# Phase zero of a hybrid attention layer in groups of four units of one kind, where it was two

## The chip, the cores and the metric

The kernel runs on all eight cores of one Trainium2 chip. Four groups of 64 tokens and two halves of the output columns make the eight shares; no core talks to another. The metric is the device time of the slowest core in microseconds: 1002.38 us, the median of two runs (1002.31 and 1002.45).

## The reference

One decoder layer on 256 tokens of width 2048, in float32. Two token mixers work side by side: a latent attention with 16 heads (MLA) and a sparse attention with 16 heads in four groups (NSA: a compressed, a selected and a window branch). They are joined by gates, and a SwiGLU network follows.

```
xn = rmsnorm(x);  proj = xn @ w_in                  # 2048 x 12144
cq, ckv, kr, q_nsa, kc, vc, ks, vs, kw, vw, g_nsa, g_merge = split(proj)
y_mla = attention(cq @ w_uq, ckv @ w_uk, ckv @ w_uv) @ w_proj_mla
y_nsa = (g0 * compressed + g1 * selected + g2 * window) @ w_proj_nsa
h = x + (sig(g_merge0) * y_mla + sig(g_merge1) * y_nsa) @ w_out
out = h + (silu(rmsnorm(h) @ w_gate) * (rmsnorm(h) @ w_up)) @ w_down
```

What matters here is the first line, the combined projection. Its columns are of two kinds. Keys, values and the kv latents are needed of all 256 tokens; queries, the query latents and the gates only of a core's own 64 tokens.

## The kernel before

**Units.** Every product with a weight is cut into tiles (`Tile`), up to 512 output columns wide, and a tile into units of mostly two chunks of 128 rows (`per_unit` 2). A unit is one transfer of weights (384 to 512 KB in phase zero), and the work on it. `schedule()` lists all 620 units in one order; SyncE issues the transfers in that order (L852), and TensorE, ScalarE, VectorE and GpSimd each walk the same list with their own part of every step. Queues are in order: an engine that waits in one step holds up all its later ones.

**Two kinds in phase zero.** A *kv* unit (left operand `x`, 256 tokens in two halves) is split first: ScalarE writes the rounded weights into `whi` (`split_hi`, up to `AHEAD` = 6 units ahead of the list, and as far as the five places of the `whi` ring allow), VectorE the rest into `wlo` (`split_lo`), and TensorE does three matmuls per chunk and half, 12 in all (L1549 to L1551). An *own* unit (left operand `xs`, 64 tokens) is multiplied as it landed, one float32 matmul per chunk (L1559; the profile shows two records for each, four per unit). There are 10 kv tiles (80 units: values, kv latents, NSA keys, compressed keys and values) and 17 own tiles (136 units: eight of queries, the query latents, eight of gates).

**The order of phase zero.** The first 8 kv units come first (`EARLY` = (8, 0)), the last 12 own units last (`COVER` = 12). The rest of both kinds is cut into groups by `in_groups`, and `weave` puts the groups into one list: the track with the lowest share done, (at + 0.5) / length, goes next. `joined` makes units of them again.

**Steps tied to units.** A tile is emptied after its last unit, and what follows from it is put into the list a fixed number of units later: the turn of the kv latents (`turn_lat_kv`, transposes on TensorE at L1531) stands 6 units behind its tile, fed by `lat_ms` at 2 and `lat_scale` at 4 on VectorE and GpSimd; the turn of the query latents (`turn_lat_q`) 7 units behind its own.

**Buffers.** The weights land in rooms of 8, 2 and 3 units of 512 KB in phase zero (`sc.rooms`, filled by `places`: the cells that come free first). The transfer of a unit waits until the last unit that held its cells has been used, which is 10 to 16 units back in the list. Phase one (MLA heads and the compression network, `mla` and `cmp_units`) follows, then the output projections, `w_out` and the feed-forward network, where all weights go to own tokens alone.

Of the kernel before, what the change touches and what calls it, by code (L numbers as in the profile page):

```python
# [180 lines left out]
def weave(*tracks):  # L181

    out, at = [], [0] * len(tracks)
    while any(a < len(t) for a, t in zip(at, tracks)):
        k = min((k for k in range(len(tracks)) if at[k] < len(tracks[k])), key=lambda k: (at[k] + 0.5) / len(tracks[k]))
        out.append(tracks[k][at[k]])
        at[k] += 1
    return out
# [15 lines left out]
def in_groups(units, n=2):  # L204

    return [units[k:k + n] for k in range(0, len(units), n)]


def joined(groups):

    return [u for g in groups for u in g]
# [167 lines left out]
def schedule():  # L379
# [67 lines left out]
    kv_units = [u for t in kv for u in t.units]  # L447
    own_units = [u for t in own for u in t.units]
    own_last = own_units[-1]
    (kv0, own0), n0 = EARLY, len(own_units) - COVER  # L450
    phase0 = weave(kv_units[:kv0], own_units[:own0])
    phase0 += joined(weave(in_groups(kv_units[kv0:]), in_groups(own_units[own0:n0]))) + own_units[n0:]


    flats = {}
# [172 lines left out]

def build(nc, A, out):
    sc = schedule()  # L630
    LOADS, _, _ = transfers(sc)
    with ExitStack() as ctx:
# [1182 lines left out]
```

How the kernel before makes its waits and increments, by code:

```python
        @block.sync  # L834
        def _(sp):
            def x_piece(q):
                sp.dma_start(x_raw[:, quarter(q), :], A["xT"][:, quarter(q), :]).then_inc(x_in[q], 16)
            sp.dma_start(gcols[:], A["gcols"]).then_inc(gcols_in, 16)
            for load, mine, off in LOADS:
                for u in load.units:
                    if u.pos < X_PIECES:
                        x_piece(u.pos)
                    if u.pos == CONSTS_AT:
                        for dst, src in consts:
                            sp.dma_start(dst, src).then_inc(const_in, 16)
                for step, signal in sc.load_place[load][2]:
                    sp.wait_ge(sem[signal], step.at[signal])
                src = A["w_half" if mine else "w_shared"][off:off + P * size(load)].rearrange("(p n) -> p n", p=P)
                sp.dma_start(load_dst(load), src).then_inc(loaded[load.n % SLOTS], 16)
            for s in sc.walk("sp"):
                if s.kind == "done_down":
                    c = slice(s["n"] * N, (s["n"] + 1) * N)
                    sp.wait_ge(sem["free_dve"], s.past(s, "free_dve"))
                    sp.dma_start(out[:, c], h[:, c]).then_inc(stored, 16)
            sp.wait_ge(stored, 16 * (OUT_COLS // N))
# [7 lines left out]
            def split_hi(s, u):  # L866
                if u["opens"]:
                    act.wait_ge(loaded[u["load"].n % SLOTS], 16 * (u["load"].n // SLOTS + 1))
                before = sc.hi_place[u][1]
                if before:
```

## Time and profile before

| | us |
|---|---|
| median of the runs | 1002.38 |
| the profiled execution, its own time | 1000.36 |
| its span on the slowest core (core 2) | 998.6 |
| spans of the eight cores | 994.5 to 998.6 |
| TensorE busy | 858.5 (86%) |
| VectorE, ScalarE, GpSimd busy | 279.9, 252.7, 87.7 |
| DMA moved | 314.11 MB, mean 315 GB/s |

The table gives busy time of each engine in the span of the slowest core. Engines overlap, so the rows don't add up. The span is the time from the first to the last instruction of that core; the execution's own time includes what lies around it.

### The profile page before, as it was taken

The numbers are of one execution on the slowest core, as the hardware profiler recorded it, in microseconds if no ns is written. First come the engines' busy times: TensorE is split into PE (matmuls) and PEld (weight loads), VectorE is DVE, ScalarE is ACT, GpSimd is POOL, SyncE is SP. The second block draws the span as 40 slices with busy tenths as digits, with TensorE's granted clock in tenths as the row PEclk, the third lists the DMA queues.
The fourth block names the chain that finished last, engine by engine and source line by source line (L and its number), as shares of the span: only waits on it lengthen the run. The fifth ranks groups of instructions, "written<-read, shape, count | busy, mean of one in ns | idle before, by whom it ended". The sixth has DMA issues, their size and how long they took to land.

```text
span 998.6 us, 11032 instructions; the slowest of 8 cores (994.5 to 998.6 us)
## 1 busy us (share of the span) xinstructions
PE 858.5 (86%) x4142; PEld 413.9 (41%) x4142; DVE 279.9 (28%) x556; ACT 252.7 (25%) x553; POOL 87.7 (9%) x185
## 2 busy tenths in 40 slices
PE   5999999989999999999999999866666667676666
PEld 4666677756666456666444443211111111111111
DVE  5334444243232344555433312211111111010000
ACT  7323334333243334433223311100000000000000
POOL 2100021411000512223100000000000000000000
PEclk9999999999999999999999999999999999999999
DMA  9999999999999999989999999999999999999996
GB/s 259 295 310 324 319 305 299 310 324 327 322 336 326 324 327 301 301 247 281 318 327 325 322 324 332 326 325 332 324 332 322 336 318 338 321 334 328 326 331 207
DMA packets 91663, 314.11 MB, mean 315 GB/s; under 512 B 10335, under 2 KB 10591, under 8 KB 91547
## 3 DMA queue, kind: packets, MB, share of 16 engines
q1 hardware_dynamic: 91531, 312.89, 97.5%
q10 hardware_dynamic: 80, 0.52, 0.2%
q8 instruction: 33, 0.54, 0.2%
q14 instruction: 19, 0.16, 0.1%
HBM read 313.11 MB, written 0.26 MB: 314 GB/s over the span
## 4 chain that ended last, share of the span: by engine, by line
PE 53%; DMA 43%; ACT 1%; DVE 1%; SPq 1%; issue 0%; DVEq 0%
PE ps L1559 22%; DMA more_raw<-w_half 20%; DMA raw<-w_half 9%; DMA whi_raw<-w_half 8%; PE ps L1549 8%; PE ps L1550 7%; PE ps L1551 7%; PE ps L1672 4%; PE ps L1531 3%; DMA raw<-w_shared 3%; DMA more_raw<-w_shared 3%; PE ps L1707 2%; DMA x_raw<-xT 1%; PE ps L1615 0%; ACT whi L864 0%
## 5 line engine op out<-in xcount | busy, mean ns | idle before, releaser
L1559 PE MATMUL ps<-more_raw,hS 128*64 128x512 f32 x432 | 117.8, 624 | 56.5 <-DMA more_raw<-w_half 55.5
L1549 PE MATMUL ps<-whi,xT_hi 128*128 128x384 f32 (+2 forms) x320 | 121.0, 378 | 13.0 <-DVE wlo L1107 11.5
L1551 PE MATMUL ps<-whi,xT_lo 128*128 128x384 f32 (+2 forms) x320 | 116.5, 364 | 0.0
L864 ACT ACTIVATE tmp<-ps 64x512 f32<-64x512 f32 (+2 forms) x71 | 33.2, 468 | 293.1 <-PE ps L1559 292.3
L1107 DVE TENSOR_TENSOR wlo<-raw,whi 128x1024 fp32r<-128x1024 f32 (+2 forms) x62 | 69.8, 1126 | 89.6 <-ACT whi L864 89.2
L864 ACT ACTIVATE whi<-raw 128x1024 fp32r<-128x1024 f32 (+2 forms) x62 | 60.0, 970 | 97.6 <-DMA raw<-w_shared 97.0
L1559 PEld LDWEIGHTS ps<-more_raw,hS 128*64 128x64 f32 x432 | 21.9, 135 | 147.1 <-DMA more_raw<-w_half 125.7
L1549 PEld LDWEIGHTS ps<-whi,xT_hi 128*128 128x128 f32 x320 | 60.6, 189 | 44.3 <-issue 30.5
L1550 PE MATMUL ps<-wlo,xT_hi 128*128 128x512 f32 (+2 forms) x212 | 78.6, 371 | 0.0
L1559 PE MATMUL ps<-raw,xS 128*64 128x512 f32 (+2 forms) x344 | 75.5, 557 | 0.0
L1551 PEld LDWEIGHTS ps<-whi,xT_lo 128*128 128x128 f32 x320 | 60.7, 190 | 6.4
L1559 PE MATMUL ps<-raw,hS 128*64 128x512 f32 x152 | 41.2, 619 | 18.0 <-DMA raw<-w_half 17.9
L1107 DVE TENSOR_TENSOR more_wlo<-more_raw,whi 128x768 fp32r<-128x768 f32 (+2 forms) x34 | 36.6, 1081 | 66.3 <-ACT whi L864 66.1
L864 ACT ACTIVATE whi<-more_raw 128x768 fp32r<-128x768 f32 (+2 forms) x34 | 32.0, 945 | 65.0 <-DMA more_raw<-w_shared 64.7
L1559 PE MATMUL ps<-more_raw,xS 128*64 128x512 f32 (+2 forms) x200 | 45.1, 555 | 0.0
L1559 PE MATMUL ps<-whi_raw,hS 128*64 128x512 f32 x120 | 32.4, 616 | 13.4 <-DMA whi_raw<-w_half 13.1
L1550 PEld LDWEIGHTS ps<-wlo,xT_hi 128*128 128x128 f32 x212 | 40.6, 191 | 4.5
L1370 DVE TENSOR_TENSOR ff_g<-ps,tmp 64x512 f32<-64x512 f32 x11 | 7.5, 683 | 123.4 <-ACT tmp L864 123.4
L1377 DVE TENSOR_TENSOR tmp<-ps,tmp 64x512 f32<-64x512 f32 x11 | 7.5, 683 | 117.4 <-ACT tmp L864 117.4
L1549 PE MATMUL ps<-whi,ckvT_hi 128*128 128x256 f32 x128 | 37.9, 296 | 1.9 <-DVE wlo L1107 1.9
L1550 PE MATMUL ps<-more_wlo,xT_hi 128*128 128x384 f32 (+2 forms) x108 | 38.2, 354 | 0.0
L1559 PEld LDWEIGHTS ps<-raw,xS 128*64 128x64 f32 x344 | 22.6, 137 | 35.7 <-issue 35.6
(256 smaller groups left out, 1060.4 us busy)
## 6 DMA issues: line engine op xcount, KB each, us to landing
more_raw<-w_half SPq DMA_DIRECT2D x152, 512.0 KB, 19.3
raw<-w_shared SPq DMA_DIRECT2D x128, 512.0 KB, 11.1
more_raw<-w_shared SPq DMA_DIRECT2D x93, 512.0 KB, 11.6
raw<-w_half SPq DMA_DIRECT2D x54, 512.0 KB, 19.3
raw<-w_shared SPq DMA_DIRECT2D x66, 384.0 KB, 11.2
whi_raw<-w_half SPq DMA_DIRECT2D x45, 512.0 KB, 19.1
more_raw<-w_shared SPq DMA_DIRECT2D x46, 384.0 KB, 11.0
whi_raw<-w_shared SPq DMA_DIRECT2D x15, 512.0 KB, 14.1
```

Source lines behind the costliest of these rows:

```text
L864: return nc.scalar.activation(dst, src, ACT.Copy, **kw)
L1107: nc.vector.tensor_tensor(raw_of(u, wlo), raw_of(u, raw), hi_of(u).bitcast(F32), ALU.subtract).then_inc(sem["lo"], 1)
L1370: nc.vector.tensor_tensor(ff_g[:, s["n"] % 2, :], ps[s["tile"].banks[0]][TOP, :], tmp[TOP, s["tmp"], :], ALU.add).then_inc(sem["free_dve"], 1)
L1377: nc.vector.tensor_tensor(u, ps[s["tile"].banks[0]][TOP, :], u, ALU.add)
L1531: return nc.tensor.transpose(dst, src, ident[0:rows, 0:rows])
L1549: nc.tensor.matmul(dst, x_hi, w_hi, start=first and not (shared and t), stop=False, skip_group_check=shared)
L1550: nc.tensor.matmul(dst, x_hi, w_lo, start=False, stop=False, skip_group_check=shared)
L1551: ins = nc.tensor.matmul(dst, x_lo, w_hi, start=False, stop=last, skip_group_check=shared)
L1559: ins = nc.tensor.matmul(dst, x, w_hi, start=c0 + c < 2, stop=c0 + c >= tile.chunks - 2, skip_group_check=True)
L1672: return nc.tensor.matmul(dst, l, r, skip_group_check=True, **kw)
L1707: return nc.tensor.matmul(dst, l, r, skip_group_check=True, **kw)
```

## The change

The groups of both kinds hold four units and no longer two. `in_groups` takes the size as its second argument, with 2 as its default; it is called elsewhere for phase one, which stays as it was.

```
-    phase0 += joined(weave(in_groups(kv_units[kv0:]), in_groups(own_units[own0:n0]))) + own_units[n0:]
+    phase0 += joined(weave(in_groups(kv_units[kv0:], 4), in_groups(own_units[own0:n0], 4))) + own_units[n0:]
```

By the rule of the weave the list of phase zero begins thus (K a kv unit, O an own one):

```
before  KKKKKKKK OO KK OOOO KK OO KK OOOO KK OOOO KK OO KK OOOO ...  KK OO + 12 O
after   KKKKKKKK OOOO KKKK OOOOOOOO KKKK OOOO KKKK OOOOOOOO KKKK ...  KKKK OOOO + 12 O
```

## Rows read from the trace of the kernel before

**Rows 1.** The page: the span, busy times, and two rows of its 40 slices.
```profile
span 998.6 us, 11032 instructions; the slowest of 8 cores (994.5 to 998.6 us)
...
PE 858.5 (86%) x4142; PEld 413.9 (41%) x4142; DVE 279.9 (28%) x556; ACT 252.7 (25%) x553; POOL 87.7 (9%) x185
...
PE   5999999989999999999999999866666667676666
...
DMA  9999999999999999989999999999999999999996
```

**Rows 2.** Table by stretch: its us, engines' busy us, granted clock, DMA share, GB/s.
```profile
25.00:100.00 75.00, 73.52 (x362) 48.56 (x362) 29.42 (x54) 25.47 (x34) 4.09 (x6) 1.00 1.00 310
100.00:150.00 50.00, 48.76 (x254) 35.36 (x254) 24.26 (x52) 19.00 (x34) 6.31 (x9) 1.00 0.99 312
150.00:175.00 25.00, 25.00 (x140) 17.97 (x141) 10.63 (x22) 10.62 (x22) 4.75 (x8) 1.00 0.96 297
175.00:200.00 25.00, 25.00 (x132) 17.53 (x132) 6.26 (x12) 8.49 (x23) 10.80 (x19) 1.00 1.00 312
200.00:325.00 125.00, 121.89 (x584) 78.55 (x582) 40.52 (x50) 42.27 (x65) 8.09 (x15) 0.99 1.00 327
325.00:375.00 50.00, 46.25 (x258) 24.86 (x256) 17.85 (x32) 17.10 (x41) 18.25 (x25) 0.97 1.00 325
375.00:475.00 100.00, 99.50 (x656) 63.48 (x653) 52.22 (x123) 41.08 (x126) 26.70 (x78) 1.00 0.94 281
...
618.00:990.00 372.00, 260.06 (x1010) 54.19 (x1008) 38.85 (x62) 31.29 (x64) 0.55 (x1) 1.00 1.00 326
```

**Rows 3.** Waits of TensorE from 30 to 320 us: us in total, times, longest.
```profile
PE ps L1531 <- DVE lat_q L1165: 2.8, 1, 2.8
PE ps L1549 <- DVE more_wlo L1107: 1.5, 1, 1.5
PE ps L1531 <- DVE lat_kv L1162: 1.2, 1, 1.2
```

**Rows 4.** Timeline at the end of phase zero: start, us, instruction, idle before it.
```profile
338.93 1.06 ACT L864 ACTIVATE whi<-raw 128x1024 fp32r<-128x1024 f32 x1 [5.61 <-DMA raw<-w_shared]
...
341.39 0.36 PE L1549 MATMUL ps<-whi,ckvT_hi 128*128 128x256 f32 x1 [1.94 <-DVE wlo L1107]
```

**Rows 5.** Timeline of TensorE over changes of kind (L1559 own, others kv).
```profile
121.41 2.80 PE L1559 MATMUL ps<-more_raw,xS 128*64 128x384 f32 x16
...
250.03 1.94 PE L1559 MATMUL ps<-raw,xS 128*64 128x512 f32 x8
251.90 0.44 PE L1549 MATMUL ps<-whi,xT_hi 128*128 128x384 f32 x1
252.18 0.34 PE L1550 MATMUL ps<-wlo,xT_hi 128*128 128x384 f32 x1
...
256.00 0.33 PE L1551 MATMUL ps<-whi,xT_lo 128*128 128x384 f32 x1
256.27 1.08 PE L1559 MATMUL ps<-raw,xS 128*64 128x512 f32 x4
...
259.85 0.45 PE L1549 MATMUL ps<-whi,xT_hi 128*128 128x384 f32 x1
```

**Rows 6.** Timeline of the kv latents, from their last matmul to their transposes.
```profile
104.18 0.39 PE L1551 MATMUL ps<-whi,xT_lo 128*128 128x512 f32 x1
...
106.32 1.25 ACT L864 ACTIVATE lat_kv<-ps,rx 128x512 f32<-128x512 f32 x2
...
112.18 1.41 DVE L1162 SCALAR_TENSOR_TENSOR lat_kv<-lat_kv,rs_lat,g_lat 128x512 f32<-128x512 f32 x2
...
113.64 0.66 PE L1531 MATMUL ps<-tables,lat_kv 128*128 128x128 f32 x4 [1.24 <-DVE lat_kv L1162]
```

**Rows 7.** DMA issues, median us to landing: 155 to 175 us, then 200 to 300.
```profile
more_raw<-w_shared SPq DMA_DIRECT2D x3, 432.0 KB, 5.8
...
raw<-w_shared SPq DMA_DIRECT2D x32, 512.0 KB, 10.9
```

## The prediction

> **What bounds the kernel now.** I read the page first, then a table by stretch, then TensorE's own waits. The page [rows 1] seems to show two full engines: TensorE is busy for 86% of the span, and the sixteen DMA engines show a 9 in all but two of the 40 slices. The reader should see in the slices that TensorE's row falls to 6 and 7 behind 60% of the span while the DMA row stays full: the last 380 us are a pure stream of weights. The table by stretch [rows 2] sorts the rest. From 200 to 325 us the DMA engines are busy for 1.00 of the time at 327 GB/s, and from 618 to 990 us, where TensorE is only 70% busy and so can't be what holds them up, they do 1.00 at 326 GB/s. The first stretch therefore runs at the speed of the stream already, though TensorE is full there too (121.89 of 125 us). The only places behind the start where the DMA engines were not full are 100 to 150 us (0.99, so 0.5 us idle), 150 to 175 us (0.96, 1.0 us idle) and 375 to 475 us (0.94, 6.0 us idle). Only those could give time back: a stream that never idles can't be shortened by reordering it, since its bytes are the same.
>
> TensorE's waits between 30 and 320 us [rows 3] are three, 5.5 us together, and none is for a DMA. So in phase zero the two resources are matched within a few per cent, and a store of landed units lies between them. That store is spent at the end of phase zero: at 338.93 us ScalarE had idled 5.61 us for a weight transfer, and TensorE then idled 1.94 us for the unit split from it [rows 4]. From there on TensorE follows the stream.
>
> **The change, part by part.**
>
> *Order.* 72 units of the kv kind are left behind the first 8, and 124 of the own kind ahead of the last 12. Both divide by four: 18 and 31 groups in place of 36 and 62. The rule of the weave (lowest share done goes first) puts one or two own groups between two kv groups, so a kv run is now always 4 units long and an own run 4 or 8 (2 or 4 before). The bytes, the widths, every matmul, every transfer (one issue for each unit on SyncE's queue) and every extra step stay; steps tied to a unit by a count of units move with it. No step is added, so no engine gets work.
>
> *Fewer changes of kind on TensorE.* The timeline [rows 5] has one full round: two own units start at 250.03, the kv pair at 251.90, the next four own units at 256.27, the next kv pair at 259.85 us. Two own units took 1.87 us and four took 3.58 us, so one own unit costs 0.855 us and the run has 0.16 us on top. Within the kv pair 22 steps lie between 252.18 and 256.00 us, 0.174 us each; its 24 matmuls took 4.37 us where 24 x 0.174 = 4.17, so 0.20 us on top. A round costs 0.36 us. Rounds fall from 36 to 18: 18 x 0.36 = 6.5 us of TensorE time, spread over the 290 us of [rows 3], so about 2.2 us of it between 100 and 200 us.
>
> *The turn of the kv latents.* It stands 6 units behind the last unit of its tile. Today that tile's last matmul starts at 104.18, ScalarE empties it at 106.32, VectorE scales at 112.18 and the transposes start at 113.64 us after a wait of 1.24 us [rows 6]: 9.5 us in all. VectorE's scaling stands behind the splits of units that land meanwhile, and that stays so. In the new order 8 own units follow this tile, so TensorE arrives after 6 own units of 384 columns; four of them took 2.80 us at 121.41 us [rows 5], so six take 4.2 us. With the chain unchanged TensorE would wait 9.5 - 4.2 = 5.3 us, 4.1 us more; if the chain shortens because two kv splits fewer are ahead of it (1 to 3 us), it is 1 to 3 us more. I take the row's +4 us. Covered while transfers in flight last: the median from issue to landing is 10 to 11 us [rows 7], so the stream goes on.
>
> *The turn of the query latents*, 7 units behind its tile, now has 4 kv units in its 7 instead of 2; a kv unit takes about 2.1 us against 0.855, so TensorE comes about 2.5 us later and the wait of 2.8 us [rows 3] mostly goes. This lies in the stretch at 1.00, where TensorE's time isn't the bound.
>
> *Sum.* TensorE: -6.5 + 4 - 2.5 = -5 us over phase zero, but it is worth time only where it removes idle time of the stream: at most the 1.5 us between 100 and 200 us [rows 2], and there the latents' stall comes first (+4 us at about 108 us against about 1.6 us won by then), so that the saving hardly gets there: I take -0.5 us, bounds -1.5 and 0. Behind 200 us the saving turns into a longer wait for data at the end of phase zero, where TensorE waits already [rows 4]; phase one starts when its weights are there, so its own 6.0 us of idle stream stay. Against this stand longer swings. A kv run of four takes 2 x 4.37 - 0.20 = 8.5 us and frees four buffers; in that time the stream at 326 GB/s moves 2.8 MB, some seven units of 384 KB. The transfers in flight cover that while they hold 5 us of work and more, as the medians of 10 us and more say; only the lowest median, 5.8 us at 155 to 175 us [rows 7], is near it. I take +0.5 us, bounds 0 and the price of the slower rival below. The sum is 0: the profiled execution took 1000.36 us for a span of 998.6 us, and the 1.8 us around it don't change. The median of the runs shown is 2.0 us above that execution, so I forecast **1002.4 us**, no change.
>
> The limit of the stream itself can be doubted. The rows show 326 to 327 GB/s at full engines [rows 2]. The Trainium skill (DMA: Bandwidth & Descriptors, Specifications) puts the limit of a core with its neighbour streaming too at about 358 GB/s; by that the stream would have 9% in hand and all of TensorE's saving would count. No stretch in these rows comes near that figure, so the sum goes by the rows.
>
> **Rivals.**
>
> *Faster: TensorE's time counts in full.* For it speaks that TensorE had no wait for a DMA in 290 us [rows 3] and that units lay landed for some us before use. Against it: full DMA engines at the rate of the pure stream, and the wait at the end of phase zero. Price: 6.5 + 2.5 - 4 = 5 us, so 997.4 us. Chance 0.13.
>
> *Slower: the kv runs drain the stream.* While four kv units are worked on, buffers come free every 2.1 us or more and the transfers in flight run out; then sixteen engines idle until the own run frees buffers in a rush. It decides where the work in flight at the start of a kv run is under about 5 us, and the latents' stall brings the stretch of 110 to 175 us closer to it, since a late TensorE holds buffers longer. The nearest row is 375 to 475 us, where TensorE holds the stream back and the share is 0.94. At that share from 30 to 200 us, 0.05 x 170 = 8 us are lost: 1010 us; 0.06 x 125 = 8 us more, if it held to 325 us, make the far bound. Against it: issue to landing of 10 us and more. Chance 0.17.
> TensorE's clock would add to this: the stretch at 325 to 375 us, with the wait of 1.94 us in it, was granted 0.97 of the higher level of 2.4 GHz, that is 0.03 x 50 = 1.5 us lost, and a longer stall for the latents could bring one more such fall to the level of 1.2 GHz. The Trainium skill (TensorE: Matmul & The Clock Gate, HAM oscillation) says that idle gaps in TensorE's work bring the lower clock; the rows agree, and the price of one fall is the row's.
>
> That the change does nothing is excluded by the order: runs of 4 and 8 must appear in the trace.
>
> **Numbers.** No change 0.65 (about 1000 to 1004.5 us), the faster rival 0.13, the slower 0.17, something unseen 0.05. The range goes from 997.5 to 1009 us: below it half of the faster rival, above it half of the slower. A difference within 2% (20 us) is about what a measurement of this kernel can't tell from no change; none of the prices reaches it. Faster by over 2%: 0.01, within: 0.96, slower: 0.03.
>
> **What would show it.** TensorE's timeline should have 16 own matmul records (4 units) in about 3.5 us and half as many changes of kind; its wait for the scaled kv latents should grow from 1.2 to about 5 us and that for the query latents shrink under 1 us. The share of the DMA engines should stay at 0.99 to 1.00 from 25 to 150 us and from 175 to 375 us, and TensorE should wait more for data at 325 to 375 us. If the end of phase zero comes 5 us earlier and the stream's rate at 200 to 325 us rises above 330 GB/s, the faster rival is right; if the share falls to 0.95 or under between 36 and 325 us, the slower one. A changed share at 375 to 475 us would show a reach into phase one that I left out.

## The result, and the profile after

The changed kernel takes 1007.45 us (median of 12 runs), the kernel before 1001.5 us (11 runs) beside it; the ratio is 1.008, with a 95% interval of 1.0044 to 1.0116. Five of the twelve runs, 1015.06 to 1024.21 us, have two cores at a clock of 0.96 to 0.97, and three of them are in that ratio; the other seven, 1004.92 to 1007.6 us, lie 4.8 us or 0.5% over the kernel before. A second pair, in which the kernel before takes 994.01 us, gave 1.0051 [1.0032, 1.0069]. The change costs about 5 us. The forecast was 1002.4 us and no change, so it was wrong; the measured time lies in its range and within 2% of the kernel before.

The page of the changed kernel: span and busy times, TensorE's and the DMA engines' busy share in 40 slices, and the GB/s of each.

```profile
span 1001.3 us, 11032 instructions; the slowest of 8 cores (992.7 to 1001.3 us)
PE 856.3 (86%) x4142; PEld 417.7 (42%) x4142; DVE 278.2 (28%) x556; ACT 251.9 (25%) x553; POOL 89.7 (9%) x185
...
PE   5979999999999899999999999866667766667766
...
DMA  9999979999999999979999999999999999999996
GB/s 260 294 302 286 312 235 322 321 328 329 324 328 316 316 337 317 324 218 320 301 339 318 329 322 329 331 323 336 325 334 319 335 326 330 324 332 324 336 322 223
```

Instructions are as many as before [rows 1]. The sixth slice, 125 to 150 us, has fallen to 7 tenths and 235 GB/s. (The other low slice, at 425 to 450 us, has its like before, in the 0.94 of [rows 2].) The table by stretch, on the same core (4, where [rows 2] show core 2), answers to [rows 2]:

```profile
25.00:100.00 75.00, 69.64 (x335) 46.59 (x334) 28.88 (x55) 25.04 (x33) 3.02 (x6) 0.95 0.99 294
100.00:150.00 50.00, 46.48 (x238) 33.47 (x238) 19.48 (x43) 17.05 (x32) 4.42 (x6) 1.00 0.89 274
150.00:175.00 25.00, 25.00 (x145) 18.05 (x143) 9.01 (x18) 8.97 (x21) 3.85 (x6) 1.00 0.99 321
175.00:200.00 25.00, 25.00 (x138) 19.30 (x136) 10.04 (x21) 9.07 (x24) 12.38 (x24) 1.00 0.99 321
200.00:325.00 125.00, 118.74 (x590) 80.87 (x587) 41.26 (x51) 42.56 (x64) 10.87 (x15) 1.00 1.00 325
325.00:375.00 50.00, 45.64 (x256) 24.98 (x255) 14.32 (x24) 15.87 (x37) 17.88 (x25) 0.97 0.98 326
375.00:475.00 100.00, 99.53 (x648) 61.76 (x648) 53.98 (x127) 43.82 (x131) 24.58 (x75) 1.00 0.94 295
```

The loss lies between 75 and 150 us. From 200 to 375 us the rows are those of before within 2 GB/s, and TensorE needs 3.15 us less for 200 to 325 us (118.74, not 121.89). That is the slowest core of each; as means of the eight cores it is 1.6 us less, and 2.6 in the second pair. Before 100 us the granted clock fell to 0.95, and from 100 to 150 us the DMA engines did 0.89 at 274 GB/s where they had done 0.99 at 312. Summed over the stretches from 25 to 200 us, with each rate the mean of eight cores, the kernel before moved 53.8 MB per core and the changed one 52.15 MB; 1.65 MB at 326 GB/s are 5.1 us. The second pair lacks 1.52 MB, 4.7 us, where its time grew by 0.51%, 5 us. The whole loss of that pair is stream time lost before 200 us. In the first pair the last weight of phase zero landed 4.4 us later (mean of the cores), near the 4.8 us above; the two profiled executions, at 1003.17 and 1000.36 us, are themselves only 2.8 us apart.

TensorE's waits from 30 to 320 us answer to [rows 3]: us in total, times, longest.

```profile
PE ps L1549 <- DVE wlo L1107: 9.0, 5, 3.4
PE ps L1531 <- DVE lat_kv L1162: 2.5, 1, 2.5
PE ps L1559 <- DMA more_raw<-w_shared: 2.0, 2, 1.6
PE ps L1549 <- DVE more_wlo L1107: 1.5, 1, 1.5
PE ps L1559 <- DMA raw<-w_shared: 0.2, 1, 0.2
```

They came to 5.5 us and are 15.2 us. The wait for the query latents is gone, as forecast. The one for the kv latents has doubled on the slowest core; six of the eight cores had none before, and all eight have 2.4 to 2.5 us now, so that it grew by 2.2 us as a mean. The largest part is waits for a transfer and for a split; 6.3 us of it lie behind 200 us, where TensorE has time to spare, and 5.4 ahead of 100 us. TensorE's timeline (start, us, instruction, idle before it) shows where the longest stands:

```profile
58.73 0.87 PE L1559 MATMUL ps<-more_raw,xS 128*64 128x384 f32 x4 [1.65 <-DMA more_raw<-w_shared]
59.94 0.87 PE L1559 MATMUL ps<-more_raw,xS 128*64 128x384 f32 x4 [0.34 <-DMA more_raw<-w_shared]
64.18 0.79 PE L1549 MATMUL ps<-whi,xT_hi 128*128 128x512 f32 x1 [3.37 <-DVE wlo L1107]
64.77 0.63 PE L1550 MATMUL ps<-wlo,xT_hi 128*128 128x512 f32 x1
...
68.61 0.62 PE L1550 MATMUL ps<-wlo,xT_hi 128*128 128x512 f32 x1
...
69.54 0.39 PE L1550 MATMUL ps<-wlo,xT_hi 128*128 128x512 f32 x1
```

The new order puts eight own units ahead of the second kv run. They are cheap for TensorE, so it catches up with the stream, waits 1.65 and 0.34 us for transfers, then 3.37 us for a kv unit that must also be split first. This place was not free of waits before: from 30 to 100 us the cores then waited 1.5 to 5.1 us, 2.9 as a mean, and now 1.9 to 5.8, 4.2 as a mean. Behind this stall the granted clock is at the lower level of 1.2 GHz: the same matmul takes 0.63 us to 68.61 us, and 0.39 us at 69.54. Six of the eight cores had such a fall between 30 and 100 us before; all eight have it now. The 32nd unit, which in both orders ends the same 16 kv and 16 own units, is used 2.6 us later than before (mean of the cores).

The kv latents answer to [rows 6]; lines of TensorE, ScalarE and VectorE in order of time:

```profile
108.19 0.39 PE L1551 MATMUL ps<-whi,xT_lo 128*128 128x512 f32 x1
...
108.62 1.27 ACT L864 ACTIVATE lat_kv<-ps,rx 128x512 f32<-128x512 f32 x2 [10.68 <-PE ps L1551]
...
113.59 1.41 DVE L1162 SCALAR_TENSOR_TENSOR lat_kv<-lat_kv,rs_lat,g_lat 128x512 f32<-128x512 f32 x2
...
115.06 0.66 PE L1531 MATMUL ps<-tables,lat_kv 128*128 128x128 f32 x4 [2.45 <-DVE lat_kv L1162]
```

From the tile's last matmul to the transposes 6.9 us pass, 9.5 before. TensorE fills 4.4 of them, with its last kv matmul and six own units, and waits 2.45 us. That is followed, 10 us later, by this (the changed kernel in 5 us, columns as in [rows 2]):

```profile
110.00:115.00 5.00, 2.60 (x18) 0.86 (x12) 4.81 (x10) 3.24 (x4) 1.50 (x1) 1.00 0.99 299
115.00:120.00 5.00, 4.95 (x27) 3.24 (x28) 4.55 (x10) 2.67 (x5) 0.00 (x0) 1.00 1.00 315
120.00:125.00 5.00, 5.00 (x26) 4.55 (x25) 3.14 (x4) 2.03 (x3) 0.00 (x0) 1.00 0.91 314
125.00:130.00 5.00, 5.00 (x29) 3.42 (x29) 1.30 (x2) 0.95 (x1) 0.00 (x0) 1.00 0.44 153
130.00:135.00 5.00, 5.00 (x28) 4.08 (x25) 0.00 (x0) 0.00 (x0) 0.00 (x0) 1.00 0.93 286
135.00:140.00 5.00, 5.00 (x26) 4.57 (x25) 0.00 (x0) 0.00 (x0) 0.00 (x0) 1.00 0.85 267
140.00:145.00 5.00, 5.00 (x32) 2.34 (x32) 0.83 (x7) 4.21 (x14) 0.91 (x2) 1.00 0.74 202
```

From 120 to 145 us TensorE is full at the full clock and waits for nothing, while the DMA engines fall to 0.44 and 0.74. VectorE and ScalarE run nothing from 130 to 140 us. The next instruction of ScalarE shows what it stands at, the emptying of a tile that TensorE hasn't finished:

```profile
140.79 0.31 ACT L864 ACTIVATE kr<-ps,rx 128x64 f32<-128x64 f32 x1 [14.23 <-PE ps L1551]
```

The queue that issues the transfers waits for TensorE too (120 to 145 us: us in total, times, longest), 20.9 of the 25 us where it was 17.2 before:

```profile
SPq L852 <- PE ps L1551: 17.2, 8, 2.3
SPq L852 <- PE ps L1559: 3.7, 7, 1.3
```

So TensorE sets the pace here, late, and the units that it hasn't used yet hold the buffers that the stream needs. The transfers in flight, which I had counted on as cover, were few. DMA issues from 120 to 145 us, median us to landing, changed kernel:

```profile
raw<-w_shared SPq DMA_DIRECT2D x13, 384.0 KB, 6.2
more_raw<-w_shared SPq DMA_DIRECT2D x5, 384.0 KB, 5.1
```

and the kernel before, same stretch:

```profile
raw<-w_shared SPq DMA_DIRECT2D x11, 384.0 KB, 9.7
more_raw<-w_shared SPq DMA_DIRECT2D x9, 384.0 KB, 8.4
```

### The profile page after: what moved, and what is told of

Its sections match the earlier page's. It is cut to its first block, busy times and chain, and to the rows that moved or that the text cites. A ratio compares the mean times of both kernels' runs of the same rounds, so it can differ in the third digit from the quotient of the medians.

```text
span 1001.3 us, 11032 instructions; the slowest of 8 cores (992.7 to 1001.3 us)
## 1 busy us (share of the span) xinstructions
PE 859.9 (86%) x4142; PEld 420.6 (42%) x4142; DVE 278.8 (28%) x556; ACT 252.1 (25%) x553; POOL 87.3 (9%) x185
## 4 chain that ended last, share of the span: by engine, by line
PE 54%; DMA 42%; DVE 1%; ACT 1%; issue 1%; SPq 0%; DVEq 0%; ACTq 0%
PE ps L1559 23%; DMA more_raw<-w_half 17%; DMA raw<-w_half 11%; PE ps L1549 7%; DMA raw<-w_shared 7%; PE ps L1551 7%; PE ps L1550 7%; DMA whi_raw<-w_half 6%; PE ps L1672 4%; PE ps L1531 4%; PE ps L1707 2%; DMA more_raw<-w_shared 2%; DVE wlo L1107 1%; PE ps L1615 0%; ACT whi L864 0%
## 5 line engine op out<-in xcount | busy, mean ns | idle before, releaser
L1559 PE MATMUL ps<-more_raw,hS 128*64 128x512 f32 x440 | 119.9, 625 | 53.3 <-DMA more_raw<-w_half 52.5
L1107 DVE TENSOR_TENSOR wlo<-raw,whi 128x1024 fp32r<-128x1024 f32 (+2 forms) x54 | 61.0, 1134 | 135.4 <-ACT whi L864 134.9
L1559 PEld LDWEIGHTS ps<-more_raw,hS 128*64 128x64 f32 x440 | 22.7, 136 | 142.8 <-DMA more_raw<-w_half 123.1
L1559 PE MATMUL ps<-raw,xS 128*64 128x512 f32 (+2 forms) x356 | 77.4, 564 | 0.2 <-DMA raw<-w_shared 0.2
L864 ACT ACTIVATE whi<-raw 128x1024 fp32r<-128x1024 f32 (+2 forms) x54 | 52.3, 979 | 85.0 <-DMA raw<-w_shared 74.8
L1550 PE MATMUL ps<-wlo,xT_hi 128*128 128x512 f32 (+2 forms) x192 | 72.9, 380 | 0.0
L1107 DVE TENSOR_TENSOR more_wlo<-more_raw,whi 128x768 fp32r<-128x768 f32 (+2 forms) x42 | 45.4, 1087 | 46.7 <-ACT whi L864 46.5
L864 ACT ACTIVATE whi<-more_raw 128x768 fp32r<-128x768 f32 (+2 forms) x42 | 39.2, 938 | 61.9 <-DMA more_raw<-w_shared 60.4
L1559 PE MATMUL ps<-raw,hS 128*64 128x512 f32 x144 | 38.8, 616 | 17.3 <-DMA raw<-w_half 17.0
L1550 PE MATMUL ps<-more_wlo,xT_hi 128*128 128x384 f32 (+2 forms) x128 | 45.2, 353 | 0.0
L1559 PE MATMUL ps<-whi_raw,hS 128*64 128x512 f32 x120 | 32.4, 617 | 14.7 <-DMA whi_raw<-w_half 14.3
L1559 PE MATMUL ps<-more_raw,xS 128*64 128x512 f32 (+2 forms) x188 | 42.4, 563 | 2.9 <-DMA more_raw<-w_shared 2.9
L1559 PEld LDWEIGHTS ps<-raw,xS 128*64 128x64 f32 x356 | 24.2, 139 | 39.3 <-issue 36.8
L1559 PE MATMUL ps<-more_raw,fS 128*64 128x512 f32 x108 | 29.1, 616 | 12.8 <-DMA more_raw<-w_half 12.6
L1550 PEld LDWEIGHTS ps<-wlo,xT_hi 128*128 128x128 f32 x192 | 37.5, 195 | 4.8
```

The costliest lines, as they stand in the source:

```text
L864: return nc.scalar.activation(dst, src, ACT.Copy, **kw)
L1107: nc.vector.tensor_tensor(raw_of(u, wlo), raw_of(u, raw), hi_of(u).bitcast(F32), ALU.subtract).then_inc(sem["lo"], 1)
L1550: nc.tensor.matmul(dst, x_hi, w_lo, start=False, stop=False, skip_group_check=shared)
L1559: ins = nc.tensor.matmul(dst, x, w_hi, start=c0 + c < 2, stop=c0 + c >= tile.chunks - 2, skip_group_check=True)
```

## The experiments

Two theories. **Lateness:** TensorE falls behind at two places (the start, the kv latents); from 100 to 200 us it has no time to spare, so it stays behind, landed units fill the buffers and the stream pauses. **Swing** (the slower rival of the prediction in its narrow sense): a kv run of four frees too few buffers, whatever came before. "Idle" below is that of the DMA engines, the stretch less their busy share of it, mean of the eight cores of the profiled execution. It is 0.4 us from 100 to 150 us for the kernel before and 5.6 for the changed one. Ratios are always to the kernel before beside it; the edits are against the changed kernel unless said otherwise.

**Both kernels again, on one chip.** The first is the kernel before unchanged, the second the changed kernel.

> The kernel before once more, profiled on the chip of the runs sent with it, as the base of their idle times. Both theories expect about 0.3 us of idle DMA engines from 100 to 150 us and 1.5 to 2 us from 150 to 200 us, mean of the cores.

> The changed kernel once more on the same chip. Expected by both theories: 5 to 6 us idle from 100 to 150 us, TensorE at unit 55 some 3 to 4 us later than the kernel before is there, and a time 0.5 to 0.8% over it.

Idle from 100 to 150 us 0.5 and 5.7 us; ratio 1.0051 [1.0032, 1.0069]. Loss and place repeat. The kernel before has in this pair, on its slowest core:

```profile
100.00:150.00 50.00, 50.00 (x263) 35.79 (x263) 23.64 (x49) 19.73 (x36) 6.55 (x9) 1.00 1.00 325
150.00:200.00 50.00, 50.00 (x268) 35.15 (x264) 19.28 (x39) 19.90 (x46) 16.66 (x27) 1.00 0.95 306
```

TensorE is busy in all 100 us. In the first half it just keeps up with the stream, in the second it holds it up: there is nothing here to make good a delay with.

**The kv latents' turn later.**

```
-    lat_turns = [sc.fill(t.last, 6 + c // 2, "turn_lat_kv", ...
+    lat_turns = [sc.fill(t.last, 10 + c // 2, "turn_lat_kv", ...
```

> The changed kernel with one step moved: the turn of the kv latents stands 10 units behind its tile instead of 6. Lateness theory (TensorE comes late to 125 us because it stood still at the start of phase zero and at the latents, the landed units fill the buffers, the stream idles): the wait of 2.45 us at the latents falls under 0.5 us on every core, the idle time of the DMA engines from 100 to 150 us falls from 6 us (mean of the cores) to about 4, and the time falls 2 us below the changed kernel. Swing theory (the kv runs of four themselves empty the queue of transfers where both kinds have 384 to 448 columns): idle time and time stay within 1 us of the changed kernel.

No wait for the latents; idle from 100 to 150 us 3.2 us; ratio 1.0036 [0.9991, 1.008]. Idle time falls by some 2.5 us. The interval is too wide to tell the time from either neighbour, and one run makes it so: without the one at 1002.25 us the other five, 988.96 to 992.02 us, give about 1.0017.

**The first 24 units in pairs.**

```
+    old = joined(weave(in_groups(kv_units[kv0:]), in_groups(own_units[own0:n0])))[:24]
+    kv1, own1 = ([u for u in us if u not in old] for us in (kv_units[kv0:], own_units[own0:n0]))
-    phase0 += joined(weave(in_groups(kv_units[kv0:], 4), in_groups(own_units[own0:n0], 4))) + own_units[n0:]
+    phase0 += old + joined(weave(in_groups(kv1, 4), in_groups(own1, 4))) + own_units[n0:]
```

> The first 24 units behind the eight kv ones in the old order (pairs), all later ones in fours. Lateness theory: the first wait after the constants falls back to the old size (mean 2.7 us on one kv unit instead of about 4 us with a fall of the clock), TensorE reaches unit 31 about 2 us earlier, and the idle time from 100 to 150 us falls to 3 us or less; time 2 to 4 us below the changed kernel. Swing theory: TensorE is earlier at unit 31, but the idle time from 100 to 150 us stays at 5 us or more and the time within 1 us of the changed kernel.

Idle from 100 to 150 us 2.0 us, the wait for the latents 0.4 us, ratio 1.0037 [1.0011, 1.0063]. Each of the two places alone holds part of the loss.

**Fours late, fours early.** The same edit with `[:104]` in place of `[:24]` (104 units behind the opening eight, 112 in all); and its mirror, fours for the first 104 and pairs behind.

> Pairs for the first 112 units, fours behind. Both theories: no idle stretch at 125 to 150 us, time within 0.2% of the kernel before (the late part is bound by the stream). The third theory, that fours cost in the late part through waits of TensorE for split units (1.7 to 2 us each at about 235 and 280 us), expects 3 us or more over the kernel before.

> Fours for the first 112 units, pairs behind. Both the lateness and the swing theory: all of the loss is here, idle time of 5 to 6 us from 100 to 150 us and a time as that of the changed kernel, 0.5 to 0.8% over the kernel before. The third theory (loss in the late part): within 0.2% of the kernel before.

Fours late: idle from 100 to 150 us 0.6 us, as in the kernel before, but only two runs to set beside the kernel before (988.76 and 989.25 us against 986.12 to 989.80), too few for a ratio. Inconclusive as a time. Fours early: idle 6.0 us, ratio 1.0072 [1.0048, 1.0097] from three runs. All of the idle time, and by the second ratio all of the loss, comes from the first half of phase zero.

**Own units in pairs again, kv units in fours.**

```
-    ... in_groups(own_units[own0:n0], 4))) + own_units[n0:]
+    ... in_groups(own_units[own0:n0], 2))) + own_units[n0:]
```

> kv units in fours as in the change, own units in pairs, so that between two kv runs there are 6 or 8 own units and never only 4. The start (units 8 to 15) and the stall at the latents stay as in the changed kernel. Swing theory: two kv runs with only four own units between them are what empties the queue at 110 to 145 us, so the idle time from 100 to 150 us falls from about 6 to 2 us or less, and the time lies 3 us or more under the changed kernel. Lateness theory: TensorE is as late as in the changed kernel, idle time 5 to 6 us and the same time within 2 us.

It is slower still, 1.0121 [1.0102, 1.0139], with 8.7 us of idle from 100 to 150 us. Its waits of TensorE (slowest core, 30 to 320 us) say why:

```profile
PE ps L1549 <- DVE wlo L1107: 7.0, 7, 2.5
PE ps L1531 <- DVE lat_kv L1162: 5.3, 1, 5.3
```

Six own units follow the tile here too, but VectorE does two kv splits (2.09 us, from 107.33 us) ahead of the latents' squares, where it does them behind in the changed kernel, and the chain takes 9.7 us. That is 5.3 us of lateness at one place, on all eight cores, and more behind it: from 100 to 150 us every core is at the lower clock level for 3.4 to 6.9 us. The idle time has grown with it, while the kv runs are as long as they were. The swing had expected less idle time from shorter own runs.

**The kernel before with the kv latents' turn two units earlier.** TensorE comes to it before its data are ready. Pairs everywhere; the edit is against the kernel before:

```
-    scaled = sc.add(t.last, 4, Step("lat_scale", ...
-    lat_turns = [sc.fill(t.last, 6 + c // 2, "turn_lat_kv", ...
+    scaled = sc.add(t.last, 3, Step("lat_scale", ...
+    lat_turns = [sc.fill(t.last, 4 + c // 2, "turn_lat_kv", ...
```

> The kernel before, all in pairs, with TensorE made late on purpose: the turn of the kv latents stands 4 units behind its tile (its scaling at 3), so TensorE waits about 4 to 5 us there instead of 1. Lateness theory: pairs then show idle DMA engines of 3 us or more from 110 to 175 us beyond the kernel before, and 0.3% more time. Swing theory: idle time grows by 1 us at most and the time stays within 0.1%.

Slowest core, its wait for the latents (30 to 320 us) and the stretch behind:

```profile
PE ps L1531 <- DVE lat_kv L1162: 3.2, 1, 3.2
```

```profile
100.00:150.00 50.00, 46.78 (x232) 33.98 (x231) 23.35 (x49) 18.98 (x34) 4.38 (x5) 0.93 0.93 287
```

Idle 3.4 us from 100 to 150 us, ratio 1.0037 [1.0022, 1.0051]: 3.7 us lost for a wait of 3.2 us (3.2 to 4.1 on the eight cores) in the order of the kernel before. The wait isn't the whole of the lateness: the clock was granted at 0.93 here, that is about 3.5 us more on this core and 2 us as a mean. Lateness alone does it, with kv runs of two units.

**Fours with both late places mended.** The edit of the first 24 units and the turn at 10 together.

> Fours of both kinds from the 33rd unit on, but the first 24 units behind the opening eight in the pair order, and the turn of the kv latents four units later: both places where TensorE fell behind under the change are mended, and the runs of four stay. Lateness alone: TensorE's waits between 30 and 150 us are no longer than in the kernel before, the DMA engines idle under 1 us from 100 to 150 us, and the ratio is 1.000 to 1.002. Swing (a kv run of four frees too few places for the stream): the DMA engines still idle about 2 us or more from 100 to 150 us with no wait of TensorE beside it, and the ratio stays at 1.003 to 1.004.

Ratio 1.0007 [0.9995, 1.0019], level with the kernel before. Slowest core:

```profile
100.00:150.00 50.00, 48.93 (x256) 36.51 (x255) 25.69 (x56) 20.69 (x38) 7.73 (x9) 1.00 0.98 308
```

Idle 1.4 us, over the 1 us that I expected and under the 2 us of the swing, and waits of up to 2.0 us for splits remained at 57 to 79 us. The start is mended only in part: from 30 to 100 us TensorE waits 3.3 us (mean of the cores), where the second pair has 3.5 in fours and 2.3 in the kernel before. In time the runs of four cost 0.2% at most. Pairs with the turn at 10 were not run; the wait for the latents that this would save, 1.2 us at most and on two of the eight cores [rows 3], is small.

**The same in eights.** `in_groups(kv1, 8)` and `in_groups(own1, 8)` in that kernel.

> As the kernel of fours with its two late places mended, but runs of eight kv units and of eight or sixteen own ones behind the first 24: twice the dose of the run length at the same start. Lateness alone: no more than the runs of four, idle DMA engines under 2 us from 100 to 150 us, ratio 1.000 to 1.003. Swing: a kv run lasts 17 us, longer than the work in flight, so the idle time of the DMA engines from 100 to 325 us grows to 5 us or more in steps that lie in the kv runs, ratio 1.006 to 1.012.

Ratio 1.0141 [1.0125, 1.0158]. The table in 5 us, slowest core:

```profile
100.00:105.00 5.00, 5.00 (x23) 4.04 (x22) 0.00 (x0) 0.00 (x0) 0.00 (x0) 1.00 0.85 247
105.00:110.00 5.00, 5.00 (x24) 3.82 (x24) 0.00 (x0) 0.09 (x1) 0.00 (x0) 1.00 0.54 159
110.00:115.00 5.00, 5.00 (x32) 2.15 (x31) 2.75 (x7) 1.18 (x2) 0.73 (x1) 1.00 0.62 161
```

Inside a kv run of eight, with TensorE full, the DMA engines fall to 0.54, and idle comes to 4.1 us from 100 to 150 us and 4.4 from 200 to 325 us, where fours idle 1.3 us there. That is the size that the swing expected. But twelve own units now stand ahead of the first run of eight, and TensorE's timeline shows a new stall ahead of the table:

```profile
84.54 0.77 PE L1551 MATMUL ps<-whi,xT_hi 128*128 128x512 f32 x1 [3.90 <-DVE wlo L1109]
```

TensorE also waited 7.8 us for the query latents, and between 150 and 320 us it was at the lower clock level for 14.9 us (0.9 in fours). So this kernel was late as well as in long runs, my expectation that it wouldn't be was wrong, and its time doesn't tell the theories apart. It shows that the loss grows steeply from fours to eights, with the stalls that come along: nothing measurable at four, 1.4% at eight.

**Own tiles in another order.** If the stretch from 100 to 200 us is short of TensorE time, it should ease when its own units carry more bytes for each kv unit beside them.

```
+    q, lat, gm = own[:8], own[8], own[9:]
+    own = [q[0], q[1], lat, q[2], gm[0], q[3], gm[1], q[4], gm[2], q[5], gm[3], q[6], gm[4], q[7]] + gm[5:]
+    for n, t in enumerate(own):
+        t.banks = own_banks[n % 2]
     kv_units = [u for t in kv for u in t.units]
```

Once with pairs (the kernel before with this edit), once with fours (the changed kernel with it).

> The kernel before in pairs, but with the own tiles in another order: two of queries, the query latents, one of queries, then gates (512 columns) and queries (384 columns) in turns, so that an own unit between 100 and 200 us carries more bytes for each kv unit beside it. If that stretch is the one where TensorE holds the stream, it is eased: idle DMA engines from 100 to 200 us fall under 1 us (0.5 and 2.3 us in the kernel before), ratio 0.996 to 1.000. If TensorE does not hold the stream there, nothing moves: idle as before, ratio 1.000.

> The changed kernel in fours with the same mixed order of own tiles. TensorE still falls behind at the start and waits at the kv latents. Lateness that the 384-column stretch can't win back: with that stretch eased the lost time is won back while transfers go on, idle DMA engines from 100 to 150 us fall from 5.7 to under 3 us, ratio 0.999 to 1.003. Swing: the runs are as long as in the changed kernel, so the idle time stays at 5 us or more and the ratio at 1.004 to 1.008.

Pairs: ratio **0.997** [0.9959, 0.9981], idle 0.5 us from 100 to 150 us and 0.5 from 150 to 200 us (0.5 and 2.3 in the kernel before of the second pair). It is faster than both kernels by the measure of this comparison, if only by 0.3%. Fours: ratio 1.0029 [0.9999, 1.0059], idle 3.0 us from 100 to 150 us and 1.2 from 75 to 100 us, at the edge of what lateness expected; without one run at 1002.8 us the other seven, 989.03 to 991.26 us, give about 1.0015. The slowest core of the kernel with pairs:

```profile
100.00:150.00 50.00, 50.00 (x251) 33.74 (x248) 23.56 (x48) 18.89 (x34) 5.60 (x7) 1.00 1.00 314
150.00:200.00 50.00, 50.00 (x265) 34.99 (x264) 17.75 (x29) 18.98 (x38) 6.13 (x12) 1.00 0.99 318
```

**All runs side by side.** TensorE's lost time from 25 to 150 us is its idle time plus what the lower clock level took (the stretch times the share of the clock that was not granted). It stands beside the idle time of the DMA engines from 100 to 150 us, both as means of the eight cores.

| kernel | TensorE lost, us | DMA idle, us | ratio |
|---|---|---|---|
| fours late | 2.6 | 0.6 | |
| before, second pair | 3.0 | 0.5 | 1 |
| mixed tiles, pairs | 3.3 | 0.5 | 0.997 |
| fours, both places mended | 5.5 | 1.4 | 1.0007 |
| fours, turn at 10 | 6.1 | 3.2 | 1.0036 |
| fours, first 24 in pairs | 6.6 | 2.0 | 1.0037 |
| pairs, turn at 4 | 7.0 | 3.4 | 1.0037 |
| mixed tiles, fours | 7.4 | 3.0 | 1.0029 |
| fours early | 8.2 | 6.0 | 1.0072 |
| eights behind 24 pairs | 8.5 | 4.1 | 1.0141 |
| changed, second pair | 9.2 | 5.7 | 1.0051 |
| kv in fours, own in pairs | 14.3 | 8.7 | 1.0121 |

The idle time goes with TensorE's lost time, with a scatter of up to 2 us, and not with the length of the runs: pairs made late lie among the fours, and the eights have no more idle time than fours that are as late. Over the kernel before, each microsecond that TensorE lost in this stretch cost the stream 0.4 to 1.1 us, and the mended fours, 2.5 us later than the kernel before, idle about 1 us more. The rest of what the eights lose doesn't lie in this stretch.

## Why the prediction was wrong

*What bounds the kernel.* Right from 200 us on. Wrong ahead of it: I read 0.96 and 0.99 of the DMA engines as "at most 1.5 us to win" and not as what they also say beside a TensorE at 25.00 of 25 us [rows 2]: this stretch is TensorE's, and whatever makes TensorE late there costs the stream.

*Fewer changes of kind.* The saving is there: -6.5 us over 290 us should give 2.8 us in the 125 us from 200 us on, and 3.15 us were measured between the slowest cores of two executions, 1.6 and 2.6 us between the means of the cores of the two pairs. As forecast it brought nothing behind 200 us: ScalarE idles 5.94 us at the end of phase zero and TensorE 2.27 us, where they had 5.61 and 1.94 us [rows 4].

```profile
345.05 1.06 ACT L864 ACTIVATE whi<-raw 128x1024 fp32r<-128x1024 f32 x1 [5.94 <-DMA raw<-w_shared]
...
347.51 0.36 PE L1549 MATMUL ps<-whi,ckvT_hi 128*128 128x256 f32 x1 [2.27 <-DVE wlo L1107]
```

*The kv latents.* Sign right, size too large: +1.2 us on the slowest cores, +2.2 as a mean, where I took +4. The chain had shortened by 2.6 us, the case that I named and did not take.

**The step that failed** is the next sentence of it: "Covered while transfers in flight last: the median from issue to landing is 10 to 11 us [rows 7], so the stream goes on." That median was of 200 to 300 us [rows 7]. In the stretch that the stall strikes it was 8.4 to 9.7 us before and 5.1 to 6.2 after. And it is no cover even where it is long: buffers are either in flight or landed and unused, and a TensorE that is late and doesn't get its time back (25.00 of 25 us busy from 150 to 200 us) turns the first into the second. In the kernel before with its turn moved up, a stall of 3.2 us and the fall of the clock behind it were followed by 3.7 us more of total time. The sum had -0.5 us for this stretch; in its place stand about 5 us of lost stream time.

*A term was missing.* The start. I followed the latents' turn through the new order and not the first groups, where eight cheap own units now stand ahead of four kv units that the stream hasn't brought yet. It was worth 2.6 us of lateness at the 32nd unit, the fall of the clock included. With the 2.2 us more at the latents that makes 4.8 us, the size of the loss. The prediction had a price for such a fall, but put the fall at the latents.

*The query latents.* Right: the wait of 2.8 us is gone, and it was worth nothing.

*The slower rival* had the place (110 to 175 us forecast, 100 to 150 measured) and came nearer in size (8 us forecast, about 5 measured). Its narrow mechanism, the length of the kv runs, costs at most 0.2% at four (the mended kernel). What decided was its second clause, a late TensorE that holds the buffers longer, which I had taken for a mere aggravation.

*What the Trainium skill states.* The 358 GB/s of the Trainium skill (DMA: Bandwidth & Descriptors, Specifications) would have left the stream room to catch up behind 200 us. It didn't: 325 GB/s from 200 to 325 us in the changed kernel, 327 before [rows 2]. On the clock the trace agrees with the Trainium skill (TensorE: Matmul & The Clock Gate, HAM oscillation): the lower level follows the stall of 3.37 us. It did not follow the 2.45 us of the latents on this core (granted 1.00 from 110 to 145 us); on three of the eight cores it did.

What stays open: whether the length of the runs does harm by itself beyond four, behind 150 us; how the 0.5% splits between start and latents (each mended alone left 0.36 to 0.37%, with wide intervals); the time of fours in the second half alone; and why the stream was slower from 75 to 100 us (below), which is 0.38 of the 1.65 MB.

## What to carry to other kernels

Where two resources are matched, look stretch by stretch for the one that is never idle, and take the durations of a cover from that stretch, not from a calmer one. A delay of the full engine there is not won back: beside the kernel before, 4, 6 and 11 us of it cost 4, 5 and 12 us (pairs made late, the change, own units in pairs), and 2.5 us at most 2. Buffers that are already landed are no reserve for the other. When units are regrouped, walk through the first groups and every step tied to a count; here both mended gave 1.0007, and a better mix of wide and narrow tiles in the tight stretch gave 0.997, more than the saving that was looked for.

## What was not expected of the hardware

At a share of 1.00 the DMA engines moved between 310 (25 to 100 us before, [rows 2]) and 331 GB/s by stretch, so the share alone doesn't tell the rate: from 75 to 100 us they did 321 GB/s at 1.00 in the kernel before and 306 at 0.99 in the changed one (means of the cores), a loss of 5% for 1% of share. The cause wasn't tried.
